# Mixer gate groups of an encoder layer: units of 512x256 in a hybrid attention, Fourier and RG-LRU kernel

## What was changed

Only the six gate groups of each mixer change. Their units become 512 rows x 256 columns (two units make one half of a group, 256 output columns), and `unit_pair` multiplies them: 16 matmuls in a unit (8 of 512 and 8 of 256 columns), 64 in a group. Half 0 of every group lies in banks 0 and 1, half 1 in banks 2 and 3, so a half is to be evacuated while TensorE does the two units of the other half. Each half takes three stages on two engines: at the even step k after its last unit ScalarE copies the second half of both banks to `gates` with the bias added (two instructions of 128x256, Identity) and signals `part_low`; VectorE, first of all at its step k, adds the other half of the banks (one instruction of 128x512) and signals `part_sum`; ScalarE, first of all at step k+1, applies Tanh in place (one instruction of 128x512). TensorE waits for `part_sum` before it uses the banks again.

```diff
 # SyncE, loads
-                        load(BASE_MIX[l], k, square(w_in[l], r, g))
+                        if g < GATE0:
+                            load(BASE_MIX[l], k, square(w_in[l], r, g))
+                        else:
+                            c = 512 * g + 256 * (r // 2)
+                            rows = slice(512 * (r % 2), 512 * (r % 2) + 512)
+                            load(BASE_MIX[l], k, w_in[l][rows, c:c + 256].rearrange("(k p) n -> p k n", p=P))
 # which half of which gate group is due at step k
+        def gate_half(k):
+            n, half = (k // 4, 0) if k % 4 == 2 else (k // 4 - 1, 1)
+            return (n, half) if k % 2 == 0 and GATE0 <= n < len(GROUPS) else None
 # ScalarE, top of step k
+                    if gate_half(k) is not None:
+                        n_g, half = gate_half(k)
+                        g = GROUPS[n_g]
+                        act.wait_ge(unit_used, B + 4 * n_g + 2 * half + 2)
+                        for m in range(2):
+                            o = l * NB + 4 * g + 2 * half + m
+                            i = act.activation(gates[:, 4 * (g - GATE0) + 2 * half + m, :], ps[:, 2 * half + m, SEQ:2 * SEQ],
+                                               ACT.Identity, bias=col[:, o:o + 1])
+                        i.then_inc(part_low, 1)
+                    if gate_half(k - 1) is not None:
+                        n_g, half = gate_half(k - 1)
+                        at = 4 * SEQ * (n_g - GATE0) + 2 * SEQ * half
+                        act.wait_ge(part_sum, half_count(l, n_g, half))
+                        i = act.activation(gflat[:, at:at + 2 * SEQ], gflat[:, at:at + 2 * SEQ], ACT.Tanh, scale=0.5)
+                        if half:
+                            i.then_inc(evac_a, 1)
-                        else:
-                            for m in range(4):
-                                gb = col2[:, O_GB + 24 * l + 4 * (g - GATE0) + m:O_GB + 24 * l + 4 * (g - GATE0) + m + 1]
-                                i = act.activation(gates[:, 4 * (g - GATE0) + m, :],
-                                                   ps[:, b0 + m // 2, SEQ * (m % 2):SEQ * (m % 2) + SEQ],
-                                                   ACT.Tanh, scale=0.5, bias=gb)
 # VectorE, top of step k
+                    if gate_half(k) is not None:
+                        n_g, half = gate_half(k)
+                        q = 4 * (n_g - GATE0) + 2 * half
+                        dve.wait_ge(part_low, half_count(l, n_g, half))
+                        dve.tensor_tensor(gates[:, q:q + 2, :], ps[:, 2 * half:2 * half + 2, 0:SEQ], gates[:, q:q + 2, :],
+                                          ALU.add).then_inc(part_sum, 1)
 # TensorE
+                        if n > GATE0 and r % 2 == 0:
+                            pe.wait_ge(part_sum, half_count(l, n - 1, r // 2))
+                        if n == GATE0 and r == 2:
+                            pe.wait_ge(evac_a, evacs(ACT_EVACS, l, n - 1))
+                            pe.wait_ge(evac_d, evacs(DVE_EVACS, l, n - 1))
-                        if r == 0:
+                        if r == 0 and n <= GATE0:
...
+                        elif n >= GATE0:
+                            unit_pair(B, k, r % 2, 2 * (r // 2))
...
+                        if r == 0 and nb < 2:
+                            pe.wait_ge(part_sum, half_count(l, len(GROUPS) - 1, nb))
                         if r == 0:
-                            pe.wait_ge(evac_a, evacs(ACT_EVACS, l, n - 2))
-                            pe.wait_ge(evac_d, evacs(DVE_EVACS, l, n - 2))
+                            if nb >= 2:
+                                pe.wait_ge(evac_d, evacs(DVE_EVACS, l, n - 2))
```

More of the change, by code:

```diff
@@ L264, in build @@
             sem("s_ps"), sem("s_max"), sem("p_exp"), sem("p_norm"), sem("pt_ps"), sem("pt_ok"), sem("av_ps"), sem("ya_h"), sem("ya_l"))
+        part_low, part_sum = sem("part_low"), sem("part_sum")
         merged, mh_ok, ml_ok = sem("merged"), sem("mh_ok"), sem("ml_ok")
@@ L290, in build, with half_count @@
         DVE_EVACS = [g < GATE0 for g in GROUPS] + [True] * len(BRANCHES)
+        def gate_half(k):
+            n, half = (k // 4, 0) if k % 4 == 2 else (k // 4 - 1, 1)
+            return (n, half) if k % 2 == 0 and GATE0 <= n < len(GROUPS) else None
+        def half_count(l, n, half):
+            return 2 * (len(GROUPS) - GATE0) * l + 2 * (n - GATE0) + half + 1
         def group_end(l, n):
@@ L650, in mixer @@
                     n = k // 4 - 1
-                    if k <= U_IN and k % 4 == 0 and n >= 0 and ACT_EVACS[n]:
+                    if gate_half(k) is not None:
[14 more added lines that the diff above has]
+                            i.then_inc(evac_a, 1)
+                    if k <= U_IN and k % 4 == 0 and n >= 0 and n < GATE0 and ACT_EVACS[n]:
                         g = GROUPS[n]
```

## The program it belongs to

```python
def hybrid_mixer(xn, rows, w_in, b_in, ...):
    proj = xn @ w_in + b_in                     # 256 x 1024 times 1024 x 6144
    q, k, v, u_f, u_x, u_g, gates = jnp.split(proj, SPLITS, axis=-1)
    y_a = neighbourhood_attention(q, k, v, rpb, rows)
    y_b = fourier_mix(u_f)
    y_c = recurrent_branch(u_x, u_g, ...)
    br = jnp.stack([y_a, y_b, y_c], axis=2)
    y_br = jnp.einsum('bskc,kcd->bskd', br, w_branch)
    g = jax.nn.sigmoid(gates).reshape(b, s, N_BRANCH, d)
    merged = jnp.sum(g * y_br, axis=2)
    return merged @ w_out
```

## Baseline

| what | before |
|---|---|
| device time, median of 3 runs | 1104.51 us (1104.29 to 1104.66) |
| profiled execution, device time | 1103.97 us |
| its span, first to last instruction | 1102.2 us |
| mean granted TensorE clock, share of full speed | 0.996 |
| steps 24 to 47 of the first mixer, about | 93 to 178 us of the span |
| the same steps of the second mixer, about | 521 to 606 us of the span |

### Profiler output for the unedited kernel

The page is one execution under the profiler, slowest core; times in us unless marked ns, Lnnn a source line. Parts: engine busy times, 40 slices in busy tenths (PEclk is TensorE's granted clock), DMA queues, the critical chain, the costliest instruction groups (busy, mean ns, idle before and its releaser), DMA issues.

```text
span 1102.2 us, 18335 instructions
## 1 busy us (share of the span) xinstructions
PE 1079.9 (98%) x6419; PEld 939.6 (85%) x6419; DVE 865.1 (78%) x1053; ACT 719.3 (65%) x952; POOL 50.5 (5%) x43
## 2 busy tenths in 40 slices
PE   7999999999999999999999999999999999999996
PEld 6989989988888888998989987788888888888884
DVE  6976885875556556687596768999999999999997
ACT  6466764455454545447766447788888888888874
POOL 1300000000000000210000000000000000000020
PEclk9999999999999999999999999999999999999998
DMA  9955446565665566955445539999999999999981
GB/s 306 245 172 170 118 151 191 159 206 185 195 191 188 186 189 202 245 150 177 134 135 173 162 129 397 396 393 397 394 396 398 392 401 392 400 391 392 377 307 40
DMA packets 151243, 281.71 MB, mean 256 GB/s; under 512 B 26832, under 2 KB 47632, under 8 KB 151184
## 3 DMA queue, kind: packets, MB, share of 16 engines
q1 hardware_dynamic: 146928, 266.69, 70.8%
q0 software_dynamic: 3808, 13.64, 3.3%
q10 hardware_dynamic: 448, 0.59, 0.2%
HBM read 275.11 MB, written 5.77 MB: 255 GB/s over the span
## 4 chain that ended last, share of the span: by engine, by line
PE 83%; DVE 9%; ACT 4%; issue 3%; DMA 0%; DVEq 0%; ACTq 0%
PE ps L1638 22%; PE ps L1640 22%; PE ps L1639 22%; PE ps L1669 6%; PE ps L1671 3%; DVE w_lo L984 3%; PE ps L1859 1%; ACT w_hi L555 1%; PE ps L2087 1%; DVE yl L984 1%; PE ps L1887 1%; ACT p_t L736 1%; PE ps L2004 1%; PE ps L1898 1%; DVE small L1206 1%
## 5 line engine op out<-in xcount | busy, mean ns | idle before, releaser
L984 DVE TENSOR_TENSOR w_lo<-raw,w_hi 128x1024 fp32r<-128x1024 f32 x268 | 327.0, 1234 | 159.1 <-ACT w_hi L555 156.3
L555 ACT ACTIVATE w_hi<-raw 128x1024 fp32r<-128x1024 f32 x268 | 281.0, 1060 | 163.8 <-PE ps L1640 113.9
L1638 PE MATMUL ps<-xx,w_hi 128*128 128x256 f32 x640 | 183.6, 287 | 0.0
L1639 PE MATMUL ps<-xx,w_hi 128*128 128x256 f32 x640 | 181.0, 283 | 0.0
L1640 PE MATMUL ps<-xx,w_lo 128*128 128x256 f32 x640 | 181.0, 283 | 0.0
L1638 PE MATMUL ps<-w_hi,xx 128*128 128x512 f32 x432 | 170.5, 395 | 1.9 <-DVE xx L1025 0.8
L1639 PE MATMUL ps<-w_lo,xx 128*128 128x512 f32 x432 | 168.3, 389 | 0.0
L1640 PE MATMUL ps<-w_hi,xx 128*128 128x512 f32 x432 | 168.2, 389 | 0.0
L984 DVE TENSOR_TENSOR w_lo<-mix,w_hi 128x1024 fp32r<-128x1024 f32 x128 | 152.6, 1220 | 5.0 <-ACT w_hi L555 1.4
L555 ACT ACTIVATE w_hi<-mix 128x1024 fp32r<-128x1024 f32 x128 | 135.1, 1062 | 29.4 <-PE ps L1640 28.9
L1638 PEld LDWEIGHTS ps<-xx,w_hi 128*128 128x128 f32 x640 | 122.7, 192 | 2.3 <-issue 2.1
(11 more groups left out here) (264 smaller groups left out, 1782.2 us busy)
## 6 DMA issues: line engine op xcount, KB each, us to landing
mix<-in_moe_w_gu_dram SPq DMA_DIRECT2D x112, 512.0 KB, 9.9
raw<-in_w_in_dram SPq DMA_DIRECT2D x96, 512.0 KB, 4.2
raw<-in_moe_w_gu_dram SPq DMA_DIRECT2D x80, 512.0 KB, 9.5
mix<-in_moe_w_down_dram SPq DMA_DIRECT2D x80, 512.0 KB, 9.8
raw<-in_ffn_w_gu_dram SPq DMA_DIRECT2D x48, 512.0 KB, 3.7
raw<-in_w_branch_dram SPq DMA_DIRECT2D x24, 512.0 KB, 4.3
raw<-in_ffn_w_down_dram SPq DMA_DIRECT2D x24, 512.0 KB, 3.5
raw<-in_w_out_dram SPq DMA_DIRECT2D x16, 512.0 KB, 4.1
```

What stands on the lines that cost most here:

```text
L555: act.activation(halves(u)[0], src, ACT.Copy).then_inc(hi_done, 1)
L984: dve.tensor_tensor(w_l, place(u)[0], w_h.bitcast(F32), ALU.subtract).then_inc(lo_done, 1)
L1638: mm(dst, ah, bh, start=first, stop=False, skip_group_check=True)
L1639: mm(dst, ah, bl, start=False, stop=False, skip_group_check=True)
```

## Forecast, written ahead of the run

TensorE bounds the whole kernel, but VectorE's full queue and the softmax chain decide in steps 24 to 48. Two mixers' 12.9 us on the profiled 1103.97, plus 0.5 for the median, give 1117.4, rounded 1117; range 1107.5 to 1121.

## On the chip

The kernel now needs 1.2% more time.

Beside 1104.29 us before (median of 5 runs, 1103.71 to 1104.66) the changed kernel takes 1116.83 us (5 runs, 1116.08 to 1117.38): a ratio of 1.0116, 95% interval 1.0105 to 1.0128. The prediction said 1117.0. The profiled execution is the slowest of the five (1117.38 us), its span is 1115.2 us, 13.0 more than before.

A forecast was written before the change was run, and what follows sets the result against it.

The forecast's parts named there:

- hidden altogether: Rival: VectorE's additions fit in gaps, TensorE stays the bound and keeps its 2.3 us credit; 1102.2 us; chance 0.08.
- TensorE's credit: In gate units, pairs of 512 and 256 columns take 0.353 us against triples' 0.359; 2.3 us off the whole kernel.
- The prices: Queue time of added instructions: two ScalarE Identities 0.72 us, Tanh of 128x512 0.50, VectorE's addition 0.61.
- The first two microseconds: Steps 26 to 28: ScalarE's wait, Identities and Tanh, then VectorE's addition, start softmax of step 28 2.1 us late.
- the step called weakest: ScalarE's 0.66 us wait for unit 25 at step 26, named among the weakest terms.
- the table's rows: Softmax delays at steps 28 to 40: predicted 2.1 to 6.9 us, measured 1.93 to 6.64.
- The relief at step 34: At step 34 the exponential no longer waits behind four Tanh: 0.4 us off, leaving softmax 4.5 us late.
- The chain: Softmax delay handed from step to step, growing from 2.1 us at step 28 to 6.9 at step 40.
- The sum: Each mixer loses 6.4 us net of its credit, 12.9 in all; median 1117.4 us, rounded 1117.
- A: Rival: only additions on VectorE's full queue count, earlier delays vanish in idle time; 1108.4 us; chance 0.18.
- C: Rival, worse than forecast: upper prices give 1119.4 us; TensorE's waits lowering its clock give 1127, chance 0.07 with the clock.
- a clock below 1.00: Sign of C: TensorE's clock falls to the lower level at waits of 1.2 to 2.5 us, up to 23 us more.

The follow-up runs named there:

- halves_no_join: The changed kernel with three 256-column matmuls per row block, so no join, no addition and no later Tanh: 1105.01 us beside 1103.98 before.
- scalar_stages: The changed kernel with three 256-column matmuls per row block and ScalarE's Identity and later Tanh kept, without VectorE's addition: 1108.89 us beside 1103.98 before.
- double_add: The changed kernel with every VectorE addition done twice, the first into a spare tile: 1127.35 us beside 1103.98 before.
- late_add: The changed kernel with VectorE's addition behind the step's softmax start and maximum, and ScalarE's Tanh behind its split: 1108.91 us beside 1103.98 before.
- last_four_groups: The change for gate groups 8 to 11 only, groups 6 and 7 as before: 1110.38 us beside 1103.84 before.
- last_two_groups: The change for the last two gate groups only, groups 6 to 9 as before: 1103.06 us beside 1103.84 before.

## Afterwards

### Why the prediction was right, point by point

**The bound.** On the page TensorE was the bound with 98%, in the stage VectorE was its equal. The result went by the stage. The rival "hidden altogether" was the answer of the page alone, 1102.2.

**TensorE's credit.** In the gate units of the kernel after, starts of pairs, with 13 more between, 14 distances:

```profile
171.70 0.39 PE L1699 MATMUL ps<-xx,w_hi 128*128 128x512 f32 x1
...
176.65 0.40 PE L1699 MATMUL ps<-xx,w_hi 128*128 128x512 f32 x1
```

4.95 / 14 = 0.354 us, against 0.359 of the earlier trace rows and 0.353 of the earlier trace rows. The credit is real, and it is small, because a matmul of 512 columns takes nearly the time of two of 256: by these rates, as an estimate, 0.353 - 0.359 / 3 = 0.233 us against 0.239. From the product of step 42 to that of step 48 it gives back 6.43 - 6.12 = 0.3 us (183.91 against 177.79 at step 48), as predicted.

**The prices.** Groups of the kernel after by line: count, busy us, mean ns, idle before.

```profile
L672 ACT ACTIVATE gates<-ps,col 128x256 f32<-128x256 f32 x48 | 19.8, 463 | 5.1 <-PE ps L1701 5.1
L1146 DVE TENSOR_TENSOR gates<-ps,gates 128x512 f32<-128x512 f32 x24 | 16.4, 684 | 2.9 <-ACT gates L672 2.6
L679 ACT ACTIVATE gates<-gates 128x512 f32<-128x512 f32 x24 | 15.0, 623 | 0.0
```

All three cost what their nearest rows had said (468, 682 and 617 ns). The 24 additions waited 2.9 us in all, 2.6 of it for ScalarE's part at step 48 of the two mixers, where nothing hangs on it: the handover itself was not the trouble.

**The first two microseconds.** The timeline of ScalarE, steps 26 to 28:

```profile
99.49 0.84 ACT L672 ACTIVATE gates<-ps,col 128x256 f32<-128x256 f32 x2 [0.51 <-PE ps L1701]
...
100.22 1.57 ACT L715 ACTIVATE mix<-ps,col 128x256 f32<-128x256 f32 x4
101.64 1.09 ACT L570 ACTIVATE w_hi<-raw 128x1024 fp32r<-128x1024 f32 x1
102.59 0.66 ACT L679 ACTIVATE gates<-gates 128x512 f32<-128x512 f32 x1
...
105.08 1.07 ACT L570 ACTIVATE w_hi<-raw 128x1024 fp32r<-128x1024 f32 x1
```

ScalarE waits 0.51 us for unit 25, does two Identities in 0.73 and the Tanh in 0.52 (the next instruction starts at 103.11), and splits unit 30 at 105.08 instead of 103.29. This is the step called weakest. The split came 0.1 us earlier than the 105.2 forecast, as unit 25 was done at 99.49 and not at 99.6, and from there to softmax it took 107.93 - 105.08 = 2.85 us instead of 2.9: together the 0.2 us between the table's rows.

**The relief at step 34.** The prediction took 0.4 us off there, since the exponential no longer waits behind four Tanh. It did not name a row of 1.28 us that moves with it, in which ScalarE loads a function table: before it stands at 120.81, ahead of the Tanh, and after it stands ahead of the exponential of step 32.

```profile
125.58 1.28 ACT L760 ACT_TABLE_LOAD   x1
...
127.76 0.51 ACT L760 ACTIVATE p_t<-p_t,small 128x256 f32<-128x256 f32 x1 [0.90 <-DVE small L1237]
```

It costs nothing: it is done 0.90 us before the maximum comes, and the exponential starts 127.76 - 126.12 = 1.64 us after its softmax, as forecast (1.63).

**The chain.** Each link has its run. Without the join the delay does not grow (halves_no_join); with ScalarE's stages alone it grows by the Tanh at steps 30, 32 and 40 (scalar_stages); with the additions doubled it grows by seven more (double_add); moved behind the maximum, and the Tanh to the end of its step, they nearly stop counting up to step 34 (late_add); with the first two groups left out it begins at step 34 with 0.6 (last_four_groups). After step 42 nothing counts (last_two_groups).

**The sum.** At step 48 the first mixer is 6.1 us late, the second 618.42 - 606.14 = 12.3, so 6.2 of its own: predicted 6.4 and 12.9 (twice 6.4 is 12.8). The span grew by 13.0. The remaining 0.7 lies behind the second mixer, in code that the change does not touch, and there at its very end. The last write of the output is issued so, before and after:

```profile
1096.68 1.87 ACTq L966 DMA_DIRECT2D out_dram<-gates  x2
...
1108.80 1.87 ACTq L990 DMA_DIRECT2D out_dram<-gates  x2
```

It is 12.1 us late; from there to the end of the span it takes 5.5 us before and 6.4 after. The other traces take 4.1 us there with every addition twice and 6.3 with the last two groups alone, so this part does not go by the size of the change. The hit is in part luck: the terms gave 1117.4, and rounding moved that to 1117; the mixers lost 0.6 us less than forecast, and in the profiled execution the 0.7 us behind them made up for it. By the medians the loss is 12.5 us against 12.9.

**The rivals.** A (only the full queue counts, 1108.4) described no trace of the change, but it is nearly what late_add is. C was half there. The prediction had called a clock below 1.00 a sign for it, and there is one. In the second mixer of the kernel after, a window of TensorE (us, busy PE, clock, DMA share, GB/s):

```profile
580.00:590.00 10.00, 8.76 (x48) 0.83 0.35 110
```

The clock did fall behind the two waits of step 38, and the product with V of step 40 came 590.32 - 577.80 = 12.5 us late instead of the 10.9 that the first mixer's pattern gives (6.1 + 4.8). At step 42 it was 597.95 - 585.36 = 12.6, on the pattern again (6.1 + 6.4): TensorE would have waited there for the split anyway, and the slow units only filled that wait. In late_add there was no such wait, and the same fall cost 1.0 us.

### What to carry to other kernels

Look for the bound in the stage, not on the page, and there count the slack of each handover: by how much does each result come ahead of the instruction that wants it? A small saving on the busiest engine (here 2.3 us) is not worth instructions on its helpers where these pass work to each other in order; what an instruction costs there is the time it holds the queue ahead of the signal, on either engine, however idle that engine looks, unless the engine was waiting at that very place. Before giving such a form up, try it where nobody waits (here the last groups), and put new work behind the signal that others want, not at the top of the step.

### What the runs showed of the hardware that was not expected

Waits of TensorE close together were followed by a fall of its clock to the lower level in one place and not in another: behind step 38 the kernel after kept 1.00 in the first mixer and had a mean of 0.83 over ten microseconds in the second, with the same waits (0.70 and 1.24 us). In late_add it is the first mixer that fell (0.60 over 4 us) and the second that kept 1.00, again with the same waits (0.61 and 1.24 us). What decides between the two is not shown; in the stage no wait of these two kernels was longer than 2.0 us. What the fall costs depends on what follows: nothing where TensorE has another wait ahead, 1.0 us where it has none.
